# Where the even layer's second to fourth step of modulation weights is projected

## The chip, the cores and the metric

One NeuronCore of a Trainium2 chip runs the whole program. The metric is the device time of one execution in microseconds (us). Engines are called PE (TensorE), DVE (VectorE), ACT (ScalarE), POOL (GpSimd) and SP (SyncE, which issues most weight transfers here); all arithmetic is in float32.

## What is computed

One inference step of a two-layer trunk over T = 384 tokens (128 of a prompt, 256 of a sample), model width 1024. Layer 0 (even) has four mLSTM heads and eight latent-attention heads from one projection, layer 1 (odd) has SSD and DeltaNet heads; both end in a mixture of 32 experts. Each layer is modulated: six vectors of width 1024 for each of two conditions (prompt, sample) come from `silu(c) @ ada_w[l] + ada_b[l]`.

```python
def trunk_layer(x, mod, P, l, ctx):
    sh1, sc1, g1, sh2, sc2, g2 = jnp.split(mod, 6, axis=-1)
    h = rms_norm(x, P['norm_mix'][l]) * (1 + sc1) + sh1
    out, st = even_mixer(h, P, l // 2, ctx)        # layer 0; odd_mixer in layer 1
    x = x + g1 * out
    h = rms_norm(x, P['norm_ffn'][l]) * (1 + sc2) + sh2
    x = x + g2 * hier_moe(h, P, l)

def even_mixer(h, P, e, ctx):
    y = h @ P['w_in_even'][e]
    q, k, v, o, ig, fg, cq, ckv, kpe = split_cols(y, EVEN_SPLIT)
    # mLSTM scan over q, k, v with gates ig, fg, forward and backward
    # latent attention over cq, ckv, kpe and the cached context, eight heads
    out = concat([hm, att]) @ P['w_out_even'][e]
```

The even layer needs shift and scale 1 (parts (0,0), (0,1)) before its projection, the other four parts of layer 0 from its output projection on, and layer 1's six parts later still.

## The kernel before

Tokens lie in three tiles of 128 (`TILES`). The **even projection** (L1027 to L1048) goes through six column blocks of `w_in_even`, called even 0 to even 5: qT and kT (four jobs of 8 matmuls each, 384 wide), then vN, oN, ta (three jobs of 8 matmuls, 512 wide) and tb (176 wide). After vN stand kN's twelve transposes. Then come the mLSTM **scan** in three pairs of units (jobs R, MR, SK, N1, ...), the transposes cqT, kvT and hmT, the attention's own projections (qf, kn, vv), and the **latent attention**: 24 steps (c, h), for each a score matmul `sc`, a row maximum and a scaling on DVE, an exponential on ACT, transposes `pT` on PE and, every second step, `pv`. After it come the output projection (job o) and the experts.

**A modulation part** (l, i) takes two steps on PE. The *row step* `mod_rows` (L1000): 16 matmuls with `silu(c)` stationary against the 1024 by 1024 block of `ada_w`, four column groups side by side (the trace counts two passes for each float32 matmul, so 32). ACT copies the result to `mod_rows`. The *column step* `mod` (L1007): four matmuls that turn it back into columns, after which DVE adds the bias (L1975). A trace row that shows x8 or x32 is one whole step.

Parts (0,0) and (0,1) are projected ahead of the even projection. The other ten are spread over eleven places by `mods_beside`: at place n stands the column step of part n - 1 and the row step of part n. Each engine calls `beside(place)` at the same place of its own order, so the orders of PE, ACT and DVE are all written by hand; the banks of PSUM follow from the list of jobs (eight banks in turn).

**The ring.** All weights up to the output projections go through three slots of 2 MB (`RING`), in the order of `plan_weights`; a part of `ada_w` is two loads, a block of `w_in_even` one. SP issues them in that order. Load n goes to slot n mod 3 and waits until the job that reads load n - 3 has been computed; only load 3 has a place of its own (`landing`). The first four loads are parts (0,0) and (0,1), so even 0 is load 4.

The wait is this line of `load` (L617 and L618), and PE takes a load by `weight`, which waits for its arrival:

```python
                if n > LANDING:
                    sp.wait_ge(*computed(*weights[n - RING][2]))
```

The experts' weights are issued by SP behind all of these; their first loads wait for the attention's last `pv` and for the last `o`.

Of the kernel before, what the change touches and what calls it, by code (L numbers as in the profile page):

```python
# [159 lines left out]
MOD_PARTS = [(l, i) for l in range(2) for i in range(6)]  # L160
MODS_FIRST = 2


def mods_beside():

    places = [("MR", 2 * pair) for pair in range(3)] + [("cqT", 0), ("hmT", 0)]
    places += [("pT", c, h) for c, h in ((0, 1), (0, 6), (1, 2), (1, 6), (2, 2), (2, 6))]
    parts = MOD_PARTS[MODS_FIRST:]
    assert len(places) == len(parts) + 1

    return {place: [("mod", *part) for part in parts[max(n - 1, 0):n]] + [("mod_rows", *part) for part in parts[n:n + 1]]
            for n, place in enumerate(places)}
# [78 lines left out]
def plan_weights():  # L251

    def ada(parts):
        return [("ada", (l, i, half), ("mod_rows", l, i)) for l, i in parts for half in range(2)]

    items = ada(MOD_PARTS[:MODS_FIRST])
    last = [("qT", 3), ("kT", 3), ("vN", 2), ("oN", 2), ("ta", 2), ("tb", 2)]
    items += [("even", n, last[n]) for n in range(6)]
    items += ada(MOD_PARTS[MODS_FIRST:])
    items += [("out", (0, half), ("o", 0, KD - 1)) for half in range(2)]  # L260
    last = [("zs", 2), ("xb", 3), ("xb", 7), ("xb", 11), ("xb", 15), ("xb", 19), ("zg", 2), ("dg",)]
    items += [("odd", n, last[n]) for n in (3, 4, 7, 5, 1, 2, 0, 6)]
    items += [("out", (1, half), ("o", 1, KD - 1)) for half in range(2)]
    return items
# [6 lines left out]
def build(nc, a, o):  # L271
# [7 lines left out]
    with es:  # L279
        sems = {}  # L280

        def S(name):
            if name not in sems:
                sems[name] = es.enter_context(nc.semaphore(name))
            return sems[name]
# [13 lines left out]
        def bank(*job):  # L299
            return psum[:, job_at[job] % BANKS, :]  # L300
# [103 lines left out]
        def carve(n, at=None):  # L404
            if at is None:
                at = used[0]
                used[0] += n
            assert at + n <= room, (at, n, room)
            used[1] = max(used[1], at + n)
            return arena[:, at:at + n]  # L410
# [76 lines left out]
        vN = carve(TILES * 512).rearrange("p (c n) -> p c n", c=TILES)  # L487
# [10 lines left out]
        cqT = carve(3 * T).rearrange("p (k t) -> p k t", k=3)  # L498
# [427 lines left out]
        def _(pe):  # L926
# [3 lines left out]
            def issue(*job):  # L930

                assert jobs[at[0]] == job, (jobs[at[0]], job)
                n = at[0]
                at[0] += 1
                if n >= BANKS:
                    pe.wait_ge(free[n % BANKS], n // BANKS)
                return psum[:, n % BANKS, :]
# [7 lines left out]
            def ready(ins, *job):  # L945
                n = job_at[job] if job else at[0] - 1
                ins.then_inc(full[n % BANKS], 1)
# [4 lines left out]
            def weight(kind, what):  # L952

                n = ring_at[0]
                assert weights[n][0:2] == (kind, what), (weights[n], kind, what)
                ring_at[0] += 1
                if n == LANDING:
                    pe.wait_ge(S("landing_full"), 16)
                    return landing
                ring_count[n % RING] += 32 if (kind, what) == ("odd", 7) else 16  # L960
                pe.wait_ge(S(f"ring{n % RING}_full"), ring_count[n % RING])
                return ring[:, n % RING, :]

            def wview(slot):
                return slot.rearrange("p (k n) -> p k n", k=KD)

            def contract(out, lhs, rhs, n, first_of=None):

                for k in range(n):
                    if first_of == 0:  # L970
                        pe.wait_ge(S("h_even" if k % 2 == 0 else "h_odd"), k // 2 + 1)
                    elif first_of is not None:
                        pe.wait_ge(S("h"), k + 1)
                    ins = mm(out, lhs(k), rhs(k), start=(k == 0), stop=(k == n - 1))  # L974
                return ins

            def tok(c):
                return slice(c * P, (c + 1) * P)
# [48 lines left out]
            for n, name in ((0, "qT"), (1, "kT")):  # L1027
                w = wview(weight("even", n))
                for h in range(4):
                    b = issue(name, h)  # L1030
                    ready(contract(b[:, 0:T], lambda k: w[:, k, h * P:(h + 1) * P], lambda k: hT[:, k, :], KD,
                                   first_of=0 if (n, h) == (0, 0) else None))
            for n, name in ((2, "vN"), (3, "oN"), (4, "ta"), (5, "tb")):
                w = wview(weight("even", n))
                width = 512 if n < 5 else IN_EVEN - 5 * 512
                for c in range(TILES):
                    b = issue(name, c)
                    ready(contract(b[:, 0:width], lambda k: hT[:, k, tok(c)], lambda k: w[:, k, 0:width], KD))
                if n == 2:
                    pe.wait_ge(*taken("kT", 3))  # L1040
                    for c in range(TILES):
                        b = issue("kN", c)
                        for h in range(4):
                            ins = nc.tensor.transpose(b[:, tok(h)], kT[:, h, tok(c)], ident)
                        ready(ins)
# [147 lines left out]
            for n in range(TILES * MLA_H):  # L1193
                c, h = divmod(n, MLA_H)
# [418 lines left out]
        def _(act):  # L1613
# [46 lines left out]
            for h in range(4):  # L1660
                act.wait_ge(*computed("kT", h))
                take(fn(kT[:, h, :], bank("kT", h)[:, 0:T], ACT.Copy), "kT", h)
            for c in range(TILES):
                act.wait_ge(*computed("oN", c))
                take(fn(oS[:, c, :], bank("oN", c), ACT.Sigmoid), "oN", c)

            act.wait_ge(S("log_inputs"), 1)
            done(fn(tf, tf, ACT.Exp, scale=-1.0), "act_own")
            done(fn(tf, tf, ACT.Ln, bias=1.0), "logarithms")
# [76 lines left out]
            for n in range(TILES * MLA_H):  # L1746
                c, h = divmod(n, MLA_H)
# [206 lines left out]
        def _(dve):  # L1954
# [26 lines left out]
            def beside(*job):  # L1981
                for name, l, i in parts_at.get(job, []):
                    if name == "mod":
                        modulation(l, i)
# [23 lines left out]
            for k in range(1, KD, 2):  # L2008
                for j, t0, t1 in SEGS:
                    ins = ts(hT[:, k, t0:t1], hT[:, k, t0:t1], amp[:, 0, 0, k, j:j + 1], modT[:, 0, 0, k, j:j + 1],  # L2010
                             ALU.mult, ALU.add)
                ins.then_inc(S("h_odd"), 1)
            for name, dst in (("vN", vN), ("kN", kN)):
                for c in range(TILES):
                    dve.wait_ge(*computed(name, c))
                    take(v.tensor_copy(dst[:, c, :], bank(name, c)), name, c)
            for c in range(TILES):
                dve.wait_ge(*computed("ta", c))
                take(v.tensor_copy(tail[:, c, 0:512], bank("ta", c)), "ta", c)
# [153 lines left out]
            for n in range(TILES * MLA_H):  # L2173
                c, h = divmod(n, MLA_H)
# [498 lines left out]
```

## Time and profile before

| | us |
|---|---|
| median of 3 runs | 1432.89 |
| lowest and highest run | 1430.74 and 1434.96 |
| the profiled execution | 1432.86 |
| its span, first to last instruction | 1431.0 |

The profile page is of one execution. Its mean granted PE clock is 0.942 of full speed (full is 2.4 GHz; the other level that the rows show is 0.50, 1.2 GHz). In the page, busy time is by engine; the timeline gives start and duration of merged groups of instructions, with the idle time ahead of them and what released it; the table of stretches gives the busy time of PE, PEld (weight loads), DVE, ACT and POOL with instruction counts, then the granted clock, the DMA engines' busy share and GB/s.

### The profile page before, as it was taken

How to read it: one execution, taken by the hardware profiler on the slowest of the kernel's cores; microseconds unless marked ns; L12 is line 12 of the kernel's file. 1: busy time of each engine (PE TensorE's matmuls, PEld its weight loads, DVE VectorE, ACT ScalarE, POOL GpSimd, SP SyncE). 2: the span in 40 equal slices, each digit the busy share in tenths (PEclk: the TensorE clock that was granted, in tenths of full speed). 3: DMA queues.
4: the chain of work that ended last, by engine and by line, in shares of the span. 5: the costliest groups of instructions: out<-in, count | busy, mean ns of one | idle time of the engine just before them, and what ended most of it. 6: DMA issues, size and time to landing. Idle time of an engine off the chain costs nothing. (4 is left out here: it accounts for less than half of the span.)

```text
span 1431.0 us, 16629 instructions
## 1 busy us (share of the span) xinstructions
PE 1265.9 (88%) x6206; PEld 766.0 (54%) x6206; DVE 508.0 (36%) x1061; ACT 357.3 (25%) x755; POOL 112.0 (8%) x136
## 2 busy tenths in 40 slices
PE   6999988989997999789799997989889989988883
PEld 3554776444883333233456546879789833333323
DVE  3000574334143111101555924677772511110114
ACT  2100413334231111111326313442451211111111
POOL 2500010000001111110000001000000011111100
PEclk9999987989998999999999998999999899999996
DMA  9952666367548999997614200010034699999971
GB/s 364 325 209 79 236 137 236 117 226 295 215 169 330 409 416 414 408 411 304 215 59 176 74 15 1 1 30 1 1 119 206 245 352 417 415 417 403 392 312 46
DMA packets 87924, 329.09 MB, mean 230 GB/s; under 512 B 19183, under 2 KB 25497, under 8 KB 66976
## 3 DMA queue, kind: packets, MB, share of 16 engines
q1 hardware_dynamic: 73424, 300.55, 54.3%
q0 software_dynamic: 14416, 27.41, 5.8%
q8 instruction: 54, 0.88, 0.3%
q14 instruction: 30, 0.25, 0.1%
HBM read 320.04 MB, written 29.53 MB: 244 GB/s over the span
## 5 line engine op out<-in xcount | busy, mean ns | idle before, releaser
L974 PE MATMUL psum<-wide,ring 128*128 128x384 f32 x704 | 236.3, 495 | 3.7 <-ACT wide L1654 1.9
L974 PEld LDWEIGHTS psum<-wide,ring 128*128 128x128 f32 x704 | 164.1, 236 | 67.9 <-issue 5.4
L1327 PE MATMUL psum<-arena 128*64 128x512 f32 x568 | 156.6, 607 | 17.5 <-DMA arena<-in_moe_w_up 10.9
L974 PE MATMUL psum<-ring,wide 128*128 128x512 f32 (+2 forms) x336 | 116.1, 507 | 0.0
L1327 PEld LDWEIGHTS psum<-arena 128*64 128x64 f32 x568 | 50.7, 140 | 117.5 <-issue 117.4
L2345 DVE TENSOR_TENSOR arena<-arena,psum 128x256 f32<-128x256 f32 x34 | 14.3, 422 | 270.0 <-ACT arena L1807 270.0
L1068 PE MATMUL psum<-arena 128*128 128x128 f32 x608 | 87.4, 296 | 6.4 <-issue 2.4
L974 PEld LDWEIGHTS psum<-ring,wide 128*128 128x128 f32 x336 | 58.3, 190 | 57.2 <-issue 56.4
L1807 ACT ACTIVATE arena<-psum 128x256 f32<-128x256 f32 x34 | 13.0, 383 | 303.7 <-PE psum L1327 303.6
L1068 PEld LDWEIGHTS psum<-arena 128*128 128x128 f32 x608 | 79.2, 207 | 12.3 <-issue 10.8
L1327 PE MATMUL psum<-ring,arena 128*64 128x512 f32 x320 | 73.7, 615 | 11.4 <-DMA ring<-in_moe_w_up 11.4
L1327 PE MATMUL psum<-wide,arena 128*64 128x512 f32 x160 | 72.2, 605 | 0.0
L838 POOL DMA_INDIRECT arena<-h_rows,slot_token x32 | 32.6, 1020 | 477.1 <-DMA h_rows<-wide 468.0
L2358 DVE TENSOR_SCALAR arena<-psum,share 128x512 f32<-128x512 f32 x34 | 25.5, 751 | 123.7 <-PE psum L1353 123.7
L849 POOL DMA_INDIRECT y_rows<-arena,slot_row x32 | 32.2, 1007 | 384.1 <-DVE arena L2358 360.8
L1353 PE MATMUL psum<-arena 128*64 128x512 f32 x224 | 54.6, 632 | 7.2 <-DVE arena L2349 7.2
L1000 PE MATMUL psum<-ring,sil 128*32 128x512 f32 x368 | 56.2, 739 | 4.1 <-DMA ring<-in_ada_w 4.1
L1327 PEld LDWEIGHTS psum<-ring,arena 128*64 128x64 f32 x320 | 25.0, 142 | 59.1 <-issue 59.1
L2187 DVE SCALAR_TENSOR_TENSOR xT<-psum,modT,xT 128x128 f32<-128x128 f32 x64 | 23.8, 413 | 86.4 <-PE psum L974 74.2
L2474 DVE SCALAR_TENSOR_TENSOR arena<-arena,colsT 128x388 f32<-128x388 f32 x80 | 49.8, 623 | 2.8
L1310 PEld LDWEIGHTS psum<-cst,arena 128*128 128x128 f32 x256 | 28.8, 146 | 39.2 <-issue 39.2
L1310 PE MATMUL psum<-cst,arena 128*128 128x128 f32 x256 | 36.7, 289 | 13.1 <-DMA arena<-h_rows,slot_token 13.1
(520 smaller groups left out, 1758.5 us busy)
## 6 DMA issues: line engine op xcount, KB each, us to landing
ring<-in_ada_w SPq DMA_DIRECT2D x23, 2048.0 KB, 13.2
arena<-in_moe_w_gate SPq DMA_DIRECT2D x24, 1024.0 KB, 13.3
arena<-in_moe_w_up SPq DMA_DIRECT2D x24, 1024.0 KB, 20.3
arena<-in_moe_w_down SPq DMA_DIRECT2D x24, 1024.0 KB, 23.3
ring<-in_moe_w_gate SPq DMA_DIRECT2D x20, 1024.0 KB, 15.1
ring<-in_moe_w_up SPq DMA_DIRECT2D x20, 1024.0 KB, 20.1
ring<-in_moe_w_down SPq DMA_DIRECT2D x20, 1024.0 KB, 21.8
ring<-in_w_in_odd SPq DMA_DIRECT2D x7, 2048.0 KB, 8.2
```

What stands on the lines that cost most here:

```text
L838: pool.indirect_dma_start(out=hrow[u], out_offset=None, in_=h_dram, in_offset=bass.IndirectOffsetOnAxis(ap=slot_token[:, n:n + 1].bitcast( ...
L849: pool.indirect_dma_start(out=y_dram[l], out_offset=bass.IndirectOffsetOnAxis(ap=slot_row[:, n:n + 1].bitcast(U32), axis=0), in_=yrow[u], ...
L974: ins = mm(out, lhs(k), rhs(k), start=(k == 0), stop=(k == n - 1))
L1000: ins = mm(b[at_:at_ + 32, :], sil[:, 4 * half + k, :], w[half][:, k, parity::2], start=(k == 0), stop=(k == 3), tile_position=(0, at_))
L1068: ins = mm(b[:, h * width:(h + 1) * width], lhs(h), rhs(h), start=True, stop=True)
L1310: ins = nc.tensor.transpose(psum[:, k // 4, tok(k % 4)], hrow[q % 2][:, tok(k)], ident)
L1327: ins = mm(psum[half, 2 + s, :].rearrange("p (w f) -> p w f", w=2), hg[s][:, k, half], gate_up_of(UNITS[q][h], k), start=(k == 0), stop=(k ...
L1353: ins = mm(psum[half, 5 + n, :], act_s[s][:, j, half], down_of(UNITS[q][h], j)[:, 512 * n:512 * n + 512], start=(j == 0), stop=(j == 1), t ...
L2187: ins = stt(xT[:, m, t0:t1], bank(name, l, m)[:, t0:t1], modT[:, l, part, m, j:j + 1], xT[:, m, t0:t1], ALU.mult, ALU.add)
L2345: tt(act_n[q % 2], sgs, psum[:, 2 + q % 2, FF:2 * FF], ALU.mult).then_inc(S(f"{kind}act"), 1)
L2358: ts(yrow[q % 2][:, 512:D], psum[:, 6, :], share[:, q:q + 1], None, ALU.mult).then_inc(S(f"{kind}yb"), 1)
L2474: ins = stt(conv[:, i, :], cin[:, i, w:w + COUT], wcol[w], conv[:, i, :], ALU.mult, ALU.add)
```

## The change

`mods_beside` gets other places. Three row steps, of parts (0,2), (0,3) and (0,4), and the first two column steps now stand ahead of vN, oN and ta in the even projection; all later parts move forward by three places, and of six places in the attention three are left, at steps (0,6), (1,4) and (2,2). `plan_weights` follows: two loads of `ada_w` now stand ahead of each of even 2, even 3 and even 4. PE, ACT and DVE call `beside` at the new places.

```diff
@@ -163,8 +163,8 @@
 
 def mods_beside():
 
-    places = [("MR", 2 * pair) for pair in range(3)] + [("cqT", 0), ("hmT", 0)]
-    places += [("pT", c, h) for c, h in ((0, 1), (0, 6), (1, 2), (1, 6), (2, 2), (2, 6))]
+    places = [("vN", 0), ("oN", 0), ("ta", 0)] + [("MR", 2 * pair) for pair in range(3)] + [("cqT", 0), ("hmT", 0)]
+    places += [("pT", c, h) for c, h in ((0, 6), (1, 4), (2, 2))]
     parts = MOD_PARTS[MODS_FIRST:]
     assert len(places) == len(parts) + 1
 
@@ -255,8 +255,12 @@
 
     items = ada(MOD_PARTS[:MODS_FIRST])
     last = [("qT", 3), ("kT", 3), ("vN", 2), ("oN", 2), ("ta", 2), ("tb", 2)]
-    items += [("even", n, last[n]) for n in range(6)]
-    items += ada(MOD_PARTS[MODS_FIRST:])
+    between = MOD_PARTS[MODS_FIRST:MODS_FIRST + 3]
+    for n in range(6):
+        if 2 <= n < 5:
+            items += ada(between[n - 2:n - 1])
+        items += [("even", n, last[n])]
+    items += ada(MOD_PARTS[MODS_FIRST + 3:])
     items += [("out", (0, half), ("o", 0, KD - 1)) for half in range(2)]
     last = [("zs", 2), ("xb", 3), ("xb", 7), ("xb", 11), ("xb", 15), ("xb", 19), ("zg", 2), ("dg",)]
     items += [("odd", n, last[n]) for n in (3, 4, 7, 5, 1, 2, 0, 6)]
@@ -1031,6 +1035,7 @@
                     ready(contract(b[:, 0:T], lambda k: w[:, k, h * P:(h + 1) * P], lambda k: hT[:, k, :], KD,
                                    first_of=0 if (n, h) == (0, 0) else None))
             for n, name in ((2, "vN"), (3, "oN"), (4, "ta"), (5, "tb")):
+                beside(name, 0)
                 w = wview(weight("even", n))
                 width = 512 if n < 5 else IN_EVEN - 5 * 512
                 for c in range(TILES):
@@ -1660,10 +1665,13 @@
             for h in range(4):
                 act.wait_ge(*computed("kT", h))
                 take(fn(kT[:, h, :], bank("kT", h)[:, 0:T], ACT.Copy), "kT", h)
+            beside("vN", 0)
+            beside("oN", 0)
             for c in range(TILES):
                 act.wait_ge(*computed("oN", c))
                 take(fn(oS[:, c, :], bank("oN", c), ACT.Sigmoid), "oN", c)
 
+            beside("ta", 0)
             act.wait_ge(S("log_inputs"), 1)
             done(fn(tf, tf, ACT.Exp, scale=-1.0), "act_own")
             done(fn(tf, tf, ACT.Ln, bias=1.0), "logarithms")
@@ -2010,10 +2018,13 @@
                     ins = ts(hT[:, k, t0:t1], hT[:, k, t0:t1], amp[:, 0, 0, k, j:j + 1], modT[:, 0, 0, k, j:j + 1],
                              ALU.mult, ALU.add)
                 ins.then_inc(S("h_odd"), 1)
+            beside("vN", 0)
             for name, dst in (("vN", vN), ("kN", kN)):
                 for c in range(TILES):
                     dve.wait_ge(*computed(name, c))
                     take(v.tensor_copy(dst[:, c, :], bank(name, c)), name, c)
+            beside("oN", 0)
+            beside("ta", 0)
             for c in range(TILES):
                 dve.wait_ge(*computed("ta", c))
                 take(v.tensor_copy(tail[:, c, 0:512], bank("ta", c)), "ta", c)
```

PE's order through the even projection, before (L974 is the projection, L1044 kN's transposes, L1063 the scan's first spread R):

```order
L974 MATMUL psum<-wide,ring 128x384 x64
L974 MATMUL psum<-ring,wide 128x512 x24
L1044 MATMUL psum<-cst,arena 128x128 x12
L974 MATMUL psum<-ring,wide 128x512 x48
L974 MATMUL psum<-ring,wide 128x176 x24
L1057 MATMUL psum<-cst,rows 128x128
L1051 MATMUL psum<-small,cst 128x12 x2
L1053 MATMUL psum<-small,cst 128x24
L1063 MATMUL psum<-cst,small 128x128 x8
L1000 MATMUL psum<-ring,sil 32x512 x16
```

Nothing but kN stands between the blocks here; the first row step follows the scan's first spread.

PE's order from the same place after (L978 is the projection, L1049 kN, L1004 a row step, L1011 a column step):

```order
L978 MATMUL psum<-wide,ring 128x384 x64
L1004 MATMUL psum<-ring,sil 32x512 x16
L978 MATMUL psum<-ring,wide 128x512 x24
L1049 MATMUL psum<-cst,arena 128x128 x12
L1011 MATMUL psum<-cst,mod_rows 128x4 x4
L1004 MATMUL psum<-ring,sil 32x512 x16
L978 MATMUL psum<-ring,wide 128x512 x24
```

A row step now follows kT, and a column and a row step follow kN; the same two rows stand again between oN and ta, and tb follows ta as before.

SP's order of ring loads, before (`in_w_in_even` are blocks of the projection, `in_ada_w` halves of a part):

```order
L642 DMA ring<-in_ada_w 128x4x1024 x3
L642 DMA arena<-in_ada_w 128x4x1024
L642 DMA ring<-in_w_in_even 128x8x512 x5
L642 DMA ring<-in_w_in_even 128x8x176
L642 DMA ring<-in_ada_w 128x4x1024 x20
L642 DMA ring<-in_w_out_even 128x4x1024 x2
```

All six blocks go out here ahead of the ten parts that follow.

The same loads after:

```order
L646 DMA ring<-in_w_in_even 128x8x512 x2
L646 DMA ring<-in_ada_w 128x4x1024 x2
L646 DMA ring<-in_w_in_even 128x8x512
L646 DMA ring<-in_ada_w 128x4x1024 x2
L646 DMA ring<-in_w_in_even 128x8x512
L646 DMA ring<-in_ada_w 128x4x1024 x2
L646 DMA ring<-in_w_in_even 128x8x512
L646 DMA ring<-in_w_in_even 128x8x176
L646 DMA ring<-in_ada_w 128x4x1024 x14
```

Six loads of `ada_w` moved from behind the projection's blocks to between them, two ahead of each of even 2, even 3 and even 4.

PE's order at the start of the latent attention, before (L1175 scores, L1204 pT, L1186 pv):

```order
L1175 MATMUL psum<-arena 128x128 x3
L1204 MATMUL psum<-cst,arena 128x128
L1175 MATMUL psum<-arena 128x128
L1007 MATMUL psum<-cst,mod_rows 128x4 x4
L1000 MATMUL psum<-ring,sil 32x512 x16
L1204 MATMUL psum<-cst,arena 128x128
L1175 MATMUL psum<-arena 128x128
L1186 MATMUL psum<-arena 64x128 x2
```

The first of the six places stands behind the second score matmul that follows pT.

And after (L1180 scores, L1209 pT, L1191 pv):

```order
L1180 MATMUL psum<-arena 128x128 x3
L1209 MATMUL psum<-cst,arena 128x128
L1180 MATMUL psum<-arena 128x128
L1209 MATMUL psum<-cst,arena 128x128
L1180 MATMUL psum<-arena 128x128
L1191 MATMUL psum<-arena 64x128 x2
```

The column and row step behind the second pT are gone; the next ones stand further on, ahead of step (0,6), as one of three places.

## Rows read from the trace of the kernel before

**Rows 1.** The page's first part: engines' busy time, share and instructions.

```profile
PE 1265.9 (88%) x6206; PEld 766.0 (54%) x6206; DVE 508.0 (36%) x1061; ACT 357.3 (25%) x755; POOL 112.0 (8%) x136
```

**Rows 2.** PE's timeline, projection: start, duration, engine, line, operation, count, [idle before].

```profile
41.92 43.21 PE L974 MATMUL psum<-wide,ring 128*128 128x384 f32 x128 [1.87 <-ACT wide L1654]
84.97 20.76 PE L974 MATMUL psum<-ring,wide 128*128 128x512 f32 x48
105.56 1.47 PE L1044 MATMUL psum<-cst,arena 128*128 128x128 f32 x12
106.88 48.53 PE L974 MATMUL psum<-ring,wide 128*128 128x512 f32 x144
```

**Rows 3.** Table of stretches, oN: length, busy times, clock, DMA share, GB/s.

```profile
106.00:127.00 21.00, 21.00 (x57) 9.81 (x56) 2.60 (x4) 2.48 (x3) 0.00 (x0) 1.00 0.18 35
```

**Rows 4.** Timeline of SyncE's queue, even projection loads (even 3 first, then even 4).

```profile
64.52 41.78 SPq L642 DMA_DIRECT2D ring<-in_w_in_even  x3
...
85.16 0.54 SPq L642 DMA_DIRECT2D ring<-in_w_in_even  x1
```

**Rows 5.** Table of stretches: steps between heads (two of five, and sum).

```profile
302.43:310.42 7.99, 7.38 (x43) 3.39 (x42) 1.33 (x6) 0.28 (x1) 0.00 (x0) 0.79 0.84 323
...
331.18:337.28 6.10, 5.79 (x42) 3.02 (x41) 0.92 (x4) 0.28 (x1) 0.00 (x0) 1.00 0.93 361
...
sum 36.81, PE 35.31 PEld 15.91 DVE 5.38 ACT 1.72 POOL 0.00; mean PE 7.06 PEld 3.18 DVE 1.08 ACT 0.34 POOL 0.00
```

**Rows 6.** Table of stretches: attention's start, four heads, the last two heads.

```profile
284.58:288.89 4.31, 1.61 (x10) 1.44 (x10) 2.02 (x10) 2.33 (x6) 0.00 (x0) 0.92 0.00 0
...
337.28:344.06 6.78, 5.95 (x48) 3.81 (x44) 4.45 (x13) 5.52 (x14) 0.00 (x0) 1.00 0.84 297
...
360.06:364.70 4.64, 3.30 (x21) 2.23 (x22) 0.76 (x3) 0.98 (x2) 0.00 (x0) 0.50 0.01 2
```

**Rows 7.** Timeline of PE: two pv with no part between them.

```profile
327.07 0.88 PE L1186 MATMUL psum<-arena 128*64 128x128 f32 x12 [0.49 <-ACT arena L1754]
...
330.38 0.88 PE L1186 MATMUL psum<-arena 128*64 128x128 f32 x12 [0.33 <-ACT arena L1754]
```

**Rows 8.** Timeline of PE: a column step and a row step in the scan.

```profile
177.46 1.93 PE L1007 MATMUL psum<-cst,mod_rows 128*128 128x4 f32 x8
179.31 3.83 PE L1000 MATMUL psum<-ring,sil 128*32 128x512 f32 x32
```

**Rows 9.** DMA issues at 64.52, 85.16, 148.27, 351.50: KB, us to landing.

```profile
ring<-in_w_in_even SPq DMA_DIRECT2D x1, 2048.0 KB, 20.6
...
ring<-in_w_in_even SPq DMA_DIRECT2D x1, 2048.0 KB, 8.2
...
ring<-in_ada_w SPq DMA_DIRECT2D x1, 2048.0 KB, 8.5
...
ring<-in_w_out_even SPq DMA_DIRECT2D x1, 2048.0 KB, 7.7
```

**Rows 10.** Table of stretches: qT's first four microseconds.

```profile
42.00:46.00 4.00, 4.00 (x8) 2.13 (x9) 1.11 (x4) 2.40 (x6) 4.00 (x9) 0.57 1.01 335
```

**Rows 11.** Timeline of PE: the same groups in scan pairs one and two.

```profile
162.97 2.05 PE L1063 MATMUL psum<-cst,small 128*128 128x128 f32 x16
164.86 1.95 PE L1068 MATMUL psum<-arena 128*128 128x128 f32 x16
...
186.82 3.78 PE L1063 MATMUL psum<-cst,small 128*128 128x128 f32 x16 [3.68 <-DVE small L2062]
190.39 3.02 PE L1068 MATMUL psum<-arena 128*128 128x128 f32 x16
```

**Rows 12.** Timeline of DVE: neg_m of the first and second scan pair.

```profile
162.74 0.17 DVE L2062 TENSOR_SCALAR small<-small 128x8 f32<-128x8 f32 x1
...
186.60 0.17 DVE L2062 TENSOR_SCALAR small<-small 128x8 f32<-128x8 f32 x1
```

## Prediction

> **What bounds the kernel now.** I read the page first: TensorE (PE) is busy for 88% of the span [rows 1], so the question is what PE waits for in the two stretches that the change touches. The timeline of PE through the even layer's projection shows four rows on end with no idle time inside them, from the start of qT to the end of tb [rows 2]. So every matmul put in there lengthens that stretch by its whole duration, and every wait comes on top. The table of stretches says that the DMA engines stand mostly idle meanwhile, at 0.18 of their time while oN runs [rows 3]: what protects PE is not the rate of the loads but their lead. Before, the slots of the ring are refilled two blocks ahead: even 4 goes out when kT has ended, and is needed after vN and oN, at 106.88 + 20.76 = 127.6 us, 42 us later [rows 2, 4].
>
> The latent attention is bound otherwise. Four heads take 6.78 us, for two of them pv follows pv after 3.31 us, and the parts between heads stand by themselves: a column step (L1007) and a row step (L1000) take 6.10 to 7.99 us [rows 5 to 7]. Do they hide anything, so that heads would run slower without them? The pair of heads that follows a part is no quicker than the pair after it: 330.38 less 327.07 is 3.31 us, and the four heads with the part's lead in them take 6.78 us, or twice 3.39 [rows 6, 7]. So a part taken out of the attention gives its own time back.
>
> **The part that is moved in.** Three row steps and two column steps now stand in the projection (three row steps since each needs its own two ring loads; the column step of the third goes to the first scan pair). At the full clock a row step takes 3.83 us and a column step 1.93 us [rows 8]: 3 x 3.83 + 2 x 1.93 = **15.4 us**, all of it on PE's path. ScalarE's copy of the rows and VectorE's addition stand at the same places in their orders, and both engines wait for PE there, so I cost them at nothing; if that cover failed, a copy and an add would be below a microsecond each.
>
> **The waits it adds.** This is the term that decides. Load n of the ring waits for the job that reads load n - 3. In the new order two modulation loads stand ahead of even 2, even 3 and even 4 each, so even 2 may go out only when kT has ended (its slot held even 1), even 3 only when vN has ended, even 4 only when oN has ended. SyncE stands at that wait with the next modulation loads behind it; those have time. So from the end of one block to the start of the next there is at least one whole load. The row nearest to this is even 4 itself, issued at 85.16 us as the only load on the queue, at kT's end: 8.2 us to landing [rows 4, 9]. Two other loads of this size alone took 7.7 and 8.5 us [rows 9]. What covers it:
> - kT to vN: one row step. 8.2 - 3.83 = 4.4 us of wait.
> - vN to oN: kN's transposes, 1.3 us (105.56 to 106.88 [rows 2]), a column step, a row step: 7.1 us. 8.2 - 7.1 = 1.1 us.
> - oN to ta: a column and a row step, 5.76 us. 8.2 - 5.76 = 2.4 us.
>
> Together **7.9 us**; with 7.7 us a load it is 6.4, with 8.5 it is 8.8. Is the first row step itself late? Its second half takes the queue place that even 3 has now, issued at 64.5 us and 20.6 us under way [rows 9], which is at 85.1, when kT ends; a little later would only use up wait that is there anyway. Even 2 then shares the DMA engines from 89 us with the two modulation loads behind it, which could cost some tenths; I leave that to the range.
>
> The Trainium skill's page "DMA: Bandwidth & Descriptors", section "Anatomy of one DMA", fits a transfer as some 2.0 us plus its bytes over 436 GB/s, which for these 2.1 MB makes an estimate of 6.8 us. This trace has 7.7 to 8.5 us for it [rows 9], and I keep the rows; by the page's fit the waits would be 4.0 us in place of 7.9, and the whole sum about +2.6.
>
> **The clock after the waits.** Dense projection work has already started once after a short idle time: after 1.87 us before qT the granted clock is 0.57 of full speed over the next 4.0 us, that is the 1.2 GHz level for part of it and 0.43 x 4.0 = 1.7 us lost [rows 2, 10]. After the scan's 3.68 us of idle the next two groups took 3.78 and 3.02 us, where the same groups take 2.05 and 1.95: 2.8 us lost [rows 11]. I take 1.7 us after the 4.4 us wait and 1.7 us after the 2.4 us wait, nothing after the 1.1 us one: **3.4 us**; bounds 1.7 and 6.2 (2.8 + 1.7 + 1.7).
>
> **The first scan pair** gets a column step that it did not have: **+1.9 us**. Could it be free? VectorE has neg_m ready at 162.9 us, just when PE's row step ends there, so PE has no wait that could take it up [rows 11, 12]. In the second pair PE waits until VectorE's neg_m at 186.8 us [rows 12], but VectorE's queue ahead of it hangs on PE's work of the first pair and moves with it. Bounds 0 and 2.4. The other scan places, cqT and hmT keep one column and one row step each, of later parts: 0.
>
> **The part that goes away.** Six places between heads become three: three row steps and three column steps leave the attention. Five full places take 36.81 us together, 7.36 us on the mean, clock losses and waits for the ring included [rows 5]; three of them are **22.1 us**. The cheapest price is 3 x 6.10 = 18.3 us. The dearest is 3 x 7.99 = 24.0, and if the last two heads, at 0.50 of the clock now after the last place, ran like the others up to 4.64 - 3.39 = 1.2 us more [rows 6]: 25.2. What could be late next is the heads' own chain, and it is what the 3.31 us show.
>
> **Sum**: 15.4 + 7.9 + 3.4 + 1.9 - 22.1 = **+6.5 us**. The experts' loads hang on the attention's end and on out's end, so all behind it shifts by this. The profiled execution took 1432.86 us with a span of 1431.0; the median of the runs is 1432.89, so I add to that: 1439.4 us, slower by 0.45%. About 0.3%, or 4.3 us, is what a measurement of this kernel can tell from no change.
>
> **Rivals.**
> - *The clock holds through the short waits*, or the dear places are the ones that leave: without the 3.4 us the sum is +3.1, with three places at 7.99 it is +4.6. Against it: both waits of more than 1.8 us that the rows show in dense stretches are followed by the lower level [rows 2, 10, 11]. It gives 1436.0 us, within 0.3%. Chance 0.24.
> - *The loads are hidden after all* and the kernel is faster: the idle DMA engines in the projection land each block within its cover. Then waits and clock losses are zero, 15.4 + 1.9 - 22.1 = -4.8, and 1428.1 us, faster by 0.33%. It decides from a landing time of 3.8 us before vN and 5.8 us before ta; each microsecond below 8.2 takes about 3 us off the sum, which with the clock loss gone crosses zero near 7.1 us. Against it: no load of this size landed in under 7.7 us [rows 9]. Chance 0.06. The Trainium skill's page "Perfetto Trace Analysis", section "Optimization Strategy", speaks for this one: stretches with different limits may gain by being interleaved, and the projection has idle DMA where the attention has not.
> - *Dearer*: the lower clock lasts longer (2.8 us after the first wait, 1.7 after both others: 6.2), the heads, now in runs of six without a part, fall to 0.50 of the clock as the last two did [rows 6], so that the attention gives back 20.0 us, half way to its cheapest price. 15.4 + 8.8 + 6.2 + 1.9 - 20.0 = +12.3, 1445.2 us. Chance 0.16.
> - That the change does not do what it says can be ruled out: the orders of PE and SyncE show the three steps and the loads where they are named.
>
> **How the numbers follow.** The forecast has 0.54; its own range is 1436 to 1443 us, and 0.06 of its chance lies below 1437.2. Slower by over 0.3%: 0.48 + 0.16 = 0.64. Within 0.3%: 0.24 + 0.06 = 0.30. Faster: 0.06. The bounds of the terms give 15.4 + 6.4 + 1.7 + 0 - 25.2 = -1.7 and 15.4 + 8.8 + 6.2 + 2.4 - 18.3 = +14.5. The range takes the lower bound nearly whole and leaves out the top of the dear case: 1432 to 1446.
>
> **What would show it.** Right: in the new trace PE has an idle time before vN, oN and ta whose releaser is the ring's DMA, about 4.4, 1.1 and 2.4 us; the stretch from the end of kT to the end of tb grows from 70.4 us (84.97 to 155.41 [rows 2]) by about 26.7; the granted clock drops at the start of vN; the attention shrinks from 80.1 us (284.58 to 364.70 [rows 6]) to about 58; the loads of even 2 to even 4 each go out at the end of the block before. Wrong: loads that land in 7 us or less, a projection without idle time, heads that slow down from 3.31 us a pair once they stand alone, or a change in time behind the attention that the shift does not explain.

## The result and the profile after

The changed kernel took 1442.05 us (median of four runs, 1436.74 to 1443.72); the kernel before, beside it, 1432.22. The ratio is 1.0061, with a 95% interval of 1.0034 to 1.0087. A second comparison with twelve runs, told below, gave 1.0029 (1.0007 to 1.0051). The change makes the kernel slower by some 0.3 to 0.6%.

PE is busy for 2.9 us longer than before, with as many instructions, at the same 88% [rows 1]:

```profile
PE 1268.8 (88%) x6206; PEld 765.0 (53%) x6206; DVE 508.0 (35%) x1061; ACT 357.4 (25%) x755; POOL 112.6 (8%) x136
```

PE's timeline of the changed kernel through the even projection, the answer to [rows 2] (L978 is the projection, L1004 a row step, L1011 a column step; start, duration, and in brackets the idle time before and what ended it):

```profile
41.16 43.19 PE L978 MATMUL psum<-wide,ring 128*128 128x384 f32 x128 [1.86 <-ACT wide L1659]
84.27 3.86 PE L1004 MATMUL psum<-ring,sil 128*32 128x512 f32 x32
92.59 22.41 PE L978 MATMUL psum<-ring,wide 128*128 128x512 f32 x48 [4.46 <-DMA ring<-in_w_in_even]
114.83 1.47 PE L1049 MATMUL psum<-cst,arena 128*128 128x128 f32 x12
116.14 1.92 PE L1011 MATMUL psum<-cst,mod_rows 128*128 128x4 f32 x8
117.99 3.81 PE L1004 MATMUL psum<-ring,sil 128*32 128x512 f32 x32
123.69 20.87 PE L978 MATMUL psum<-ring,wide 128*128 128x512 f32 x48 [1.89 <-DMA ring<-in_w_in_even]
144.39 1.80 PE L1011 MATMUL psum<-cst,mod_rows 128*128 128x4 f32 x8
146.12 3.81 PE L1004 MATMUL psum<-ring,sil 128*32 128x512 f32 x32
154.19 29.49 PE L978 MATMUL psum<-ring,wide 128*128 128x512 f32 x96 [4.26 <-DMA ring<-in_w_in_even]
```

Where four rows stood on end, PE now waits three times for the ring: 4.46 us before vN, 1.89 before oN, 4.26 before ta. From the end of kT to the end of tb it takes 99.4 us (84.27 to 183.68) instead of 70.4.

SyncE's queue in the same kernel, the answer to [rows 4], and the time from issue to landing of even 2, even 3 and even 4, which answers to [rows 9]:

```profile
84.37 0.55 SPq L646 DMA_DIRECT2D ring<-in_w_in_even  x1
...
115.03 0.55 SPq L646 DMA_DIRECT2D ring<-in_w_in_even  x1
...
144.58 5.95 SPq L646 DMA_DIRECT2D ring<-in_w_in_even  x2
```

```profile
ring<-in_w_in_even SPq DMA_DIRECT2D x1, 2048.0 KB, 8.2
...
ring<-in_w_in_even SPq DMA_DIRECT2D x1, 2048.0 KB, 8.6
...
ring<-in_w_in_even SPq DMA_DIRECT2D x1, 2048.0 KB, 9.6
```

The last row of the queue is even 4 and, behind it, even 5. Each of the three blocks goes out within 0.1 us of the end of the block before it and lands 8.2 to 9.6 us later. In the kernel before, even 4 went out when kT had ended, 42 us ahead of its use.

The table of stretches of the changed kernel (length, busy times of PE, PEld, DVE, ACT, POOL, then granted clock, DMA share, GB/s): the first 4 us of vN and of ta, the first scan pair, and the attention, to be held against [rows 6] and [rows 10]:

```profile
92.59:96.60 4.01, 4.01 (x6) 1.89 (x7) 0.00 (x0) 0.00 (x0) 0.00 (x0) 0.61 1.02 380
154.19:158.20 4.01, 4.01 (x6) 1.86 (x7) 0.00 (x0) 0.00 (x0) 0.00 (x0) 0.63 1.00 311
185.51:205.74 20.23, 18.48 (x152) 15.43 (x153) 12.54 (x32) 9.22 (x29) 0.00 (x0) 1.00 0.81 304
311.03:369.24 58.21, 50.83 (x307) 29.80 (x308) 28.60 (x100) 30.04 (x86) 0.00 (x0) 0.82 0.31 109
```

After the two long waits the clock is at its lower level for part of the next 4 us; after the wait of 1.89 us oN runs in 20.87 us, as it does without a wait. The first scan pair is 1.9 us longer than in the kernel before (18.36 us there, from 157.23 to 175.59), and the attention takes 58.21 us, 21.9 less than the 80.12 of before.

In this profiled pair the changed kernel is 0.7 us ahead when kT ends, pays 29.0 + 1.9 us, gains 3.7 us between the first scan pair and the queries' projection in work that was not touched, and gets 21.9 back in the attention: 4.5 us behind at the attention's end (369.24 against 364.70), 3.9 at the end of the span. The untouched 3.7 us differ from execution to execution: that stretch takes 74.87 us in the kernel before, 71.16 here, 72.74 in the second execution of the changed kernel and 74.66 in the one with only even 5 held. A part is the granted clock after the same wait of 3.7 us in the second scan pair: the two groups behind it took 3.78 and 3.02 us before [rows 11] and 2.05 and 1.95 here. The second execution is 8.8 us behind at the attention's end.

### The profile page after: what moved, and what is told of

It is laid out like the page before. It is cut to its first block and busy times, and to the rows that moved or that the text cites. A ratio compares the mean times of both kernels' runs of the same rounds, so it can differ in the third digit from the quotient of the medians.

```text
span 1434.9 us, 16629 instructions
## 1 busy us (share of the span) xinstructions
PE 1268.8 (88%) x6206; PEld 765.0 (53%) x6206; DVE 508.0 (35%) x1061; ACT 357.4 (25%) x755; POOL 112.6 (8%) x136
## 5 line engine op out<-in xcount | busy, mean ns | idle before, releaser
L978 PE MATMUL psum<-wide,ring 128*128 128x384 f32 x704 | 238.2, 498 | 3.9 <-ACT wide L1659 1.9
L978 PEld LDWEIGHTS psum<-wide,ring 128*128 128x128 f32 x704 | 165.2, 238 | 68.7 <-issue 6.9
L1332 PE MATMUL psum<-arena 128*64 128x512 f32 x568 | 160.2, 618 | 16.3 <-DMA arena<-in_moe_w_up 9.6
L978 PE MATMUL psum<-ring,wide 128*128 128x512 f32 (+2 forms) x336 | 120.7, 521 | 10.6 <-DMA ring<-in_w_in_even 10.6
L978 PEld LDWEIGHTS psum<-ring,wide 128*128 128x128 f32 x336 | 60.4, 199 | 71.7 <-issue 57.7
L1073 PE MATMUL psum<-arena 128*128 128x128 f32 x608 | 85.6, 292 | 7.8 <-DVE arena L2090 3.7
L1358 PE MATMUL psum<-arena 128*64 128x512 f32 x224 | 53.9, 625 | 7.2 <-DVE arena L2360 7.2
L1004 PE MATMUL psum<-ring,sil 128*32 128x512 f32 x368 | 51.5, 682 | 1.4 <-DMA arena<-in_ada_w 0.8
L1315 PE MATMUL psum<-cst,arena 128*128 128x128 f32 x256 | 36.7, 289 | 10.9 <-DMA arena<-h_rows,slot_token 10.9
## 6 DMA issues: line engine op xcount, KB each, us to landing
ring<-in_ada_w SPq DMA_DIRECT2D x23, 2048.0 KB, 13.4
```

The source lines that it names most:

```text
L1004: ins = mm(b[at_:at_ + 32, :], sil[:, 4 * half + k, :], w[half][:, k, parity::2], start=(k == 0), stop=(k == 3), tile_position=(0, at_))
L1073: ins = mm(b[:, h * width:(h + 1) * width], lhs(h), rhs(h), start=True, stop=True)
L1315: ins = nc.tensor.transpose(psum[:, k // 4, tok(k % 4)], hrow[q % 2][:, tok(k)], ident)
L1332: ins = mm(psum[half, 2 + s, :].rearrange("p (w f) -> p w f", w=2), hg[s][:, k, half], gate_up_of(UNITS[q][h], k), start=(k == 0), stop=(k ...
L1358: ins = mm(psum[half, 5 + n, :], act_s[s][:, j, half], down_of(UNITS[q][h], j)[:, 512 * n:512 * n + 512], start=(j == 0), stop=(j == 1), t ...
```

## Experiments

The theory: the loss is the ring's lead. Two loads ahead of each block push that block's load to the end of the block before. Rivals: PE's work for the steps is what costs; or the projection has no room for more loads, however they are placed.

**The changed kernel again**, in more runs, timed together with the next three.

> The changed kernel as it is, timed against the kernel before in more rounds, with a second profile. If the prediction's terms are the whole story, the waits before vN, oN and ta come out near 4.5, 1.9 and 4.3 us again, and the difference lies between 5 and 12 us; what differs between two profiles of it should then be the granted clock in the scan, by some 2 to 4 us. If the spread of its runs (1436.7 to 1443.7) has another cause, the waits for the ring or the attention differ between the two profiles by that much.

Measured: 1437.68 us against 1433.6, ratio 1.0029 (1.0007 to 1.0051). Its waits are 4.49, 2.36 and 4.20 us, the stretch from kT's end to tb's end 101.7 us. The medians differ by 4.1 us, just under the expected 5 to 12.

**One load a part instead of two.**

```diff
-            items += ada(between[n - 2:n - 1])
+            items += ada(between[n - 2:n - 1])[:1]
...
+                    if (l, i) in MOD_PARTS[MODS_FIRST:MODS_FIRST + 3]:
+                        w = [weight("ada", (l, i, 0)).rearrange("p (k n) -> p k n", k=4)] * 2
```

> Each of the three parts moved into the projection uses one ring load in place of two (its row step reads the first half twice, so these three parts are not what the reference has); PE's instructions are the same. With one load between two blocks, load n - 3 of even 2 is even 0, one block earlier. Theory (the ring's lead): no idle time before vN, oN and ta, no lower clock there, so 10.6 + 3.4 = 14 us less than the changed kernel, about 1428 us, which is 4 us faster than before. Rival (the steps themselves and contention of the transfers are what costs): some wait stays, and it ends within 5 us of the changed kernel, 1437 us or more.

Measured: 1425.75 us, ratio 0.9947 (0.9923 to 0.997); 11.9 us under the changed kernel timed with it. PE's timeline of this kernel, with the same steps as above:

```profile
84.08 3.80 PE L1007 MATMUL psum<-ring,sil 128*32 128x512 f32 x32
87.81 20.87 PE L978 MATMUL psum<-ring,wide 128*128 128x512 f32 x48
108.52 1.47 PE L1052 MATMUL psum<-cst,arena 128*128 128x128 f32 x12
109.83 1.92 PE L1014 MATMUL psum<-cst,mod_rows 128*128 128x4 f32 x8
111.68 3.80 PE L1007 MATMUL psum<-ring,sil 128*32 128x512 f32 x32
115.42 20.87 PE L978 MATMUL psum<-ring,wide 128*128 128x512 f32 x48
...
141.62 28.03 PE L978 MATMUL psum<-ring,wide 128*128 128x512 f32 x96
```

All three waits are gone and so are both clock losses, with PE's work unchanged: 85.6 us for the stretch. So the price of the steps alone is 15.2 us, and the other 13.8 us of the changed kernel's stretch come from the second load of each part. SyncE's queue shows the lead restored: even 2 goes out at 63.54 us here, even 4 at 115.55, 26 us ahead of ta. Half of the added data is gone as well, so this run alone doesn't tell the lead from the amount; the halves below do.

**A quarter of the row steps, both loads kept.**

```diff
+                    steps = 1 if (l, i) in MOD_PARTS[MODS_FIRST:MODS_FIRST + 3] else 4
-                    for k in range(4):
+                    for k in range(steps):
```

> The three row steps in the projection do a quarter of their matmuls (4 of 16; these three parts are wrong), the ring loads stay as in the changed kernel. Theory (the load sets the gap between blocks): the gaps from kT to vN, vN to oN and oN to ta stay at 8.2 to 9.8 us each, idle time takes the place of the 3 x 2.9 us of matmuls, and the time stays within 2 us of the changed kernel, 1440 to 1444 us; the clock may fall a little longer. Rival (PE's work in the projection is the price): 8.6 us less, about 1433 us.

Measured: 1440.56 us, ratio 1.0058 (1.0037 to 1.0078). PE's timeline:

```profile
84.72 1.11 PE L1005 MATMUL psum<-ring,sil 128*32 128x512 f32 x8
93.13 22.51 PE L978 MATMUL psum<-ring,wide 128*128 128x512 f32 x48 [7.30 <-DMA ring<-in_w_in_even]
...
125.31 23.48 PE L978 MATMUL psum<-ring,wide 128*128 128x512 f32 x48 [5.57 <-DMA ring<-in_w_in_even]
```

8.2 us of PE's work are gone and the waits are 8.0 us longer, 18.6 in all: vN still begins 8.4 us after kT ends. oN, whose wait is now 5.57 us, takes 23.48 us, so the clock falls there too. The rival that PE's work is the cost falls: in the first gap the load sets the time, and the step hides in it. The median is 2.9 us over the changed kernel's, a little more than the expected 2; the two intervals overlap.

**The three parts left out.**

```diff
+    return {place: [one for one in some if one[1:] not in parts[:3]] for place, some in every.items()}
...
-            items += ada(between[n - 2:n - 1])
+            pass
```

> The changed kernel without the three parts in the projection: neither their loads nor their row and column steps are there (those parts of the modulation are constants, so the result is not the reference's). The attention has its three places as in the changed kernel. Theory: the projection is as long as before (70.4 us), the attention takes about 58 us in place of 80.1, and the whole is 22 us faster than before, about 1410 us. Rival (heads that stand alone in runs of six slow down, or the gain is lost behind the attention): 1414 us or more.

Measured: 1405.57 us, ratio 0.9813 (0.9776 to 0.985); span 28.5 us under the kernel before, where 22 were expected. Its attention, in the table of stretches:

```profile
283.70:342.85 59.15, 51.06 (x305) 29.70 (x306) 28.58 (x100) 30.04 (x86) 0.00 (x0) 0.83 0.32 107
```

At the attention's end it is 21.9 us ahead of the kernel before (342.85 against 364.70), with a projection of 70.4 us as there. Of these, 0.7 us were there when kT ended; the attention itself is 21.0 us shorter (59.15 against 80.12), and that is the worth of three places, without any cost. The other 6.6 us lie behind the attention, where constants stand in place of modulation. What makes them is not shown, so they are not counted; in the other kernels the part behind the attention runs from 4.9 us shorter to 3.3 us longer than before.

**TensorE kept busy in the waits.**

```diff
+                        keep_busy(b, 4 if n in (2, 4) else 0)
+                        w = wview(weight("even", n))
```

> The changed kernel, with four matmuls of 128 x 512 on constants put into the first PSUM bank of blocks vN and ta, ahead of the wait for the ring; the block's own first matmul overwrites them, so the result is the same. Theory (the two falls of the granted clock to about 0.61, at 92.6 and 154.2 us, come from TensorE standing still in the waits of 4.46 and 4.26 us): with the gap filled, vN takes 20.9 us in place of 22.4 to 22.6 and ta with tb 28.0 in place of 29.5 to 31.1, the waits recorded before them fall below 3 us because the filler stands in them, the blocks still begin at the same moment, and the median is 3 to 4 us under the changed kernel's: about 1434. Rival (the clock falls for another reason, or the filler delays the block as much as it saves): the blocks keep their 22.5 and 30, and the median stays at 1437 to 1438 or goes above it.

Measured: 1435.39 us, ratio 1.0012 (0.9995 to 1.003). PE's timeline (L947 is the filler):

```profile
89.32 3.70 PE L947 MATMUL psum<-cst 128*128 128x512 f32 x8
93.84 20.87 PE L978 MATMUL psum<-ring,wide 128*128 128x512 f32 x48 [0.82 <-DMA ring<-in_w_in_even]
...
149.14 3.70 PE L947 MATMUL psum<-cst 128*128 128x512 f32 x8
153.24 28.03 PE L978 MATMUL psum<-ring,wide 128*128 128x512 f32 x96 [0.40 <-DMA ring<-in_w_in_even]
```

vN and ta with tb take 20.87 and 28.03 us, as without any wait: the clock's price is 1.5 us after each of the two long waits (22.41 and 29.49 in the changed kernel), and it comes from PE standing still. The stretch is 95.7 us, 3.7 less than in the changed kernel. The ratio is 0.0017 below that of the changed kernel's second comparison, which the two intervals can't tell from nothing; the durations decide.

**Even 5 held back.**

```diff
+                if (kind, what) == ("even", 5):
+                    sp.wait_ge(ring_full[2], 80)
```

> The changed kernel, with the issue of even 5, and of all that stands behind it on SyncE, held until even 4 has landed. Theory (even 4 took 9.6 us instead of 8.2 to 8.6 because even 5, with its short rows, was issued 5.4 us behind it and shares the 16 engines): even 4 lands in 8.2 to 8.6 us, the wait before ta falls from 4.2 to 2.8 to 3.2, and nothing waits for even 5 because it still has the length of ta, about 21 us; the median is 1 us under the changed kernel's, which 3 rounds hardly tell, so the wait and the landing decide. Rival (the third load is longer for another reason): even 4 keeps 9.6 and the wait keeps 4.2.

Measured: 1440.86 us, ratio 1.0046 (1.0026 to 1.0066), the wait before ta 4.12 us, even 4 in 9.4 us. The theory on even 5 falls. The table of stretches over that one load, from its issue to its landing, with nothing behind it on the queue (the last three columns are clock, DMA share and GB/s):

```profile
145.58:147.00 1.42, 1.42 (x7) 1.42 (x7) 0.00 (x0) 0.60 (x1) 0.00 (x0) 1.00 0.05 7
147.00:152.50 5.50, 3.92 (x33) 1.03 (x33) 0.17 (x1) 0.60 (x1) 0.00 (x0) 1.00 1.00 353
152.50:155.05 2.55, 0.00 (x1) 0.01 (x1) 0.00 (x0) 0.00 (x0) 0.00 (x0) 1.00 0.18 63
```

The load has 1.4 us almost without bytes, 5.5 us at 353 GB/s, and then 2.5 us in which the engines are at 0.18 of their time and move the last 0.16 MB. Even 4 in the kernel before, which took 8.2 us, has the same first two parts (49 GB/s for 1.42 us, 342 for 5.50) and then 1.3 us to its landing. So that tail, not a neighbour, is what makes this load longer. From 153.1 to 154.6 us the share is 0.06, the time of one of the 16 engines. What holds the last bytes was not tried and stays open.

**Two parts in halves, one load and half a row step ahead of each of vN, oN, ta and tb.**

```diff
+    at_place = {("vN", 0): [("mod_rows", *parts[0])], ("oN", 0): [("mod_half", *parts[0])],
+                ("ta", 0): [("mod", *parts[0]), ("mod_rows", *parts[1])], ("tb", 0): [("mod_half", *parts[1])]}
...
+        if n >= 2:
+            items += [(*between[n - 2][0:2], read_by[n - 2])]
+        items += [("even", n, last[n])]
```

> The kernel before, with two parts instead of three moved beside the even layer's projection, and each split so that one ring load of 2.1 MB and half a row step lie ahead of each of vN, oN, ta and tb; no two of a part's loads follow each other, so an even load is again issued while the block before last is computed. The first scan pair keeps the extra column step; four places are left in the attention. Theory (the cost in the projection is the ring's lead, not the work): no wait for the ring before vN, oN, ta and tb above 0.5 us, the stretch from the end of kT to the end of tb 70.4 + 9.6 (two parts' row steps of 3.8 and one column step of 1.9) = 80 us, the first pair +1.9, the attention shorter by two of its six steps, about 2/3 of the 21.9 us that leaving out three gave, 14.7: 3 us under the kernel before, 1430 to 1431. Rival (the engines' share of DMA is what runs out, so each load delays the blocks however it is placed): waits of 2 to 4 us before two or three blocks, and a median 3 to 6 us over the kernel before.

Measured: 1428.06 us against 1434.44, ratio 0.9968 (0.9943 to 0.9993). PE's timeline (L981 the projection, L1010 half a row step):

```profile
84.63 2.01 PE L1010 MATMUL psum<-ring,sil 128*32 128x512 f32 x16
86.56 20.87 PE L981 MATMUL psum<-ring,wide 128*128 128x512 f32 x48
...
108.67 2.00 PE L1010 MATMUL psum<-ring,sil 128*32 128x512 f32 x16
110.61 20.87 PE L981 MATMUL psum<-ring,wide 128*128 128x512 f32 x48
```

No wait, no clock loss, 80.5 us for the stretch where 80 were expected. Even 4 takes 10.9 us from issue to landing here, longer than in the changed kernel, and costs no wait, as it goes out 24 us ahead of ta. Four more loads in the projection add no wait when they stand one by one, so the rival of no room for loads falls too, for four; six one by one were not tried. The kernel's own terms, 10.1 in the projection, 1.7 in the first pair and 13.4 less in the attention, make -1.6 us, where 3 less were expected and the medians differ by 6.4; the rest is not accounted for.

**The same, with the attention's first place at head 0.**

```diff
-    rest += [("pT", c, h) for c, h in ((0, 6), (1, 2), (1, 6), (2, 2))]
+    rest += [("pT", c, h) for c, h in ((0, 0), (0, 6), (1, 4), (2, 2))]
```

> As the kernel with the halves, but the attention's four places are its head 0 of row block 0, head 6 of block 0, head 4 of block 1 and head 2 of block 2: the first stands where TensorE waits 2.7 us for the first softmax, and where the granted clock is at half after it. Theory: the step fills an idle stretch, costs 3 to 5 us less there than between later heads, and the median is 6 to 8 us under the kernel before, about 1426; it would be the fastest of the kernels with the reference's result. Rival (the row step of 3.8 to 5.4 us still delays the chain of heads by its whole length): the same as the kernel with the halves, 1430 to 1431.

Measured: 1426.77 us, ratio 0.9947 (0.9922 to 0.9971). The attention of the kernel with halves, from its table of stretches, and then of this one:

```profile
299.86:366.60 66.74, 58.66 (x345) 32.84 (x346) 28.77 (x101) 30.59 (x87) 0.00 (x0) 0.82 0.44 158
```

```profile
294.29:357.61 63.32, 56.95 (x344) 32.15 (x344) 28.77 (x101) 30.64 (x87) 0.00 (x0) 0.84 0.47 167
```

3.4 us are gained in the attention, inside the expected 3 to 5. The later places differ as well, with (1, 4) in place of (1, 2) and (1, 6), so this pair alone does not show that the first place is the cause; the next run does. Against the halves alone the medians differ by 1.3 us, less than the intervals can tell.

**The first place alone, in the kernel before**, and then the last kernel again.

```diff
-    places += [("pT", c, h) for c, h in ((0, 1), (0, 6), (1, 2), (1, 6), (2, 2), (2, 6))]
+    places += [("pT", c, h) for c, h in ((0, 0), (0, 6), (1, 2), (1, 6), (2, 2), (2, 6))]
```

> The kernel before with one edit: the first of the six steps in the attention stands beside head 0 of row block 0 instead of head 1. Nothing is moved into the projection. Theory (a step costs less where TensorE stands idle for 2.7 us before the first softmax result, and brings the clock back earlier): the attention is 3 to 4 us shorter, 76 to 77 us, as it was 3.4 us shorter between the two kernels with halves (66.7 and 63.3); median 3 to 4 us under the kernel before. Rival (the 3.4 us between those two was chance): 80 us, and no difference.

Measured: 1430.26 us against 1433.02, ratio 0.9977 (0.996 to 0.9994); the attention 74.66 us, 5.5 shorter, more than the expected 3 to 4, and the median 2.8 us lower, a little less. So the first place does shorten the attention by itself.

> The kernel with halves and the first place at head 0, again, on the chip of this call, as the one to compare the next with: ratio to the kernel before 0.992 to 0.997, as it was 0.9947.

Measured: 1426.22 us, ratio 0.9939 (0.9918 to 0.9961), with 61.5 us of attention.

**One step ahead of the small rope matmul.**

```diff
+            beside("kpR")
             b = issue("kpR")
             pe.wait_ge(*taken("kpT"))
...
-            beside("hmT", 0)
```

> As that kernel, with one more place changed: the step that stood behind the small matmul of the rope part (which waits 3.96 us for ScalarE's copy) stands ahead of it, so that its column and row steps of 7 us fill that wait. Theory: the wait of 3.9 to 4.0 us before the small matmul disappears, the stretch from the first transposes behind the scan to the queries' projection shrinks by about 4 us, from 15.9 to about 12, and the median is 3 to 4 us under the kernel with halves: about 1423, the fastest. Rival (ScalarE, which copies the row step's result behind the copy that the small matmul waits for, is what the stretch hangs on): the wait moves to the transposes behind it, and nothing is gained.

Measured: 1424.74 us, ratio 0.9924 (0.9901 to 0.9948), the lowest median, but not for the reason given. PE's timeline there (L1033 column step, L1026 row step, L1160 the small matmul):

```profile
250.99 2.03 PE L1033 MATMUL psum<-cst,mod_rows 128*128 128x4 f32 x8 [3.62 <-DVE modT L2004]
253.51 5.55 PE L1026 MATMUL psum<-ring,sil 128*32 128x512 f32 x32 [0.49 <-DMA ring<-in_ada_w]
258.99 0.61 PE L1160 MATMUL psum<-arena,cst 32*32 32x256 f32 x2
```

The wait has moved to the column step, which waits for VectorE's addition of the part before, and that stands in VectorE's queue behind the scaling of the scan's output (3.24 us, up to 250.73). The stretch from the first transposes behind the scan to the queries' projection takes 16.0 us where it took 15.7 in the kernel it was to beat: nothing gained, and the theory falls, in another way than its rival said. Its 1.5 us lower median lies within both intervals. The kernels with halves and the first place at head 0 beat the kernel before, and by their ratios to it the changed one too.

## Why the prediction was right or wrong, point by point

The direction and the size held; one term, the waits, lay outside its own bounds.

- *Steps moved in*, 15.4 us: 3.86 + 1.92 + 3.81 + 1.80 + 3.81 = 15.2. Right.
- *Waits for the ring*, 4.4, 1.1 and 2.4 us, 7.9 together, at most 8.8: measured 4.46, 1.89 and 4.26, 10.6 together, and 11.1 and 10.5 in the two other executions of the same order. The places, the releaser and the moment of issue are as told; the mis-sized term is the load, which I took at 8.2 us three times over. Even 2 took 8.2, even 3 8.6, even 4 9.6, which is 1.8 of the 2.7 us; the rest is mostly cover, as the timeline's rows overlap by 0.1 to 0.2 us where I added their durations. The bounds of 7.7 to 8.5 were those of three rows, and too narrow: with the quarter steps even 3 took 9.6 and even 4 8.3 at the same two places. That even 2 shares the engines with the loads behind it cost nothing. The Trainium skill's fit ("DMA: Bandwidth & Descriptors", "Anatomy of one DMA — SWDGE (gpsimd) path", 2.0 us and bytes over 436 GB/s) gave an estimate of 6.8 us. That section states it for transfers issued from GpSimd, and these are issued from SyncE; they took 8.1 to 9.6 us in the three waits of these runs, with 353 GB/s over the middle 5.5 us of one of them and 2.5 us of tail.
- *Clock after the waits*, 3.4 us, none after the short one: 1.5 + 1.5 = 3.0, none after 1.89 us, and 0 with the waits filled. Right in size in this execution; in the second one of the changed kernel the loss is 1.7 after vN's wait and 3.1 after ta's. That nothing follows the short wait is luck in part: it was taken at 1.1 us and came out at 1.89 and 2.36, no shorter than the 1.87 us before qT by which the term was sized, and yet oN starts at a clock of 1.00. So the argument from the two waits of more than 1.8 us, both followed by the lower level, did not carry over to this one.
- *First scan pair*, +1.9: 20.23 - 18.36 = 1.87. Right.
- *Attention*, -22.1: -21.9 in the changed kernel, and -21.0 with the three parts left out. Two pv with no part between them are 3.32 us apart (335.25 and 338.57), so the heads hide nothing, as said. The dear rival's fall of the clock did come, in the first heads (0.50 from 314.6 to 327.6 us, into the next row step). The attention as a whole still gave back what was forecast; the last pv, at half clock before (1.55 us), takes 0.88.
- *The sum*, +6.5: the measured terms give 15.2 + 10.6 + 3.0 + 1.9 - 21.9 = +8.8, the medians +9.8, +4.1 and +6.4 (the last for the kernel with even 5 held). 2.7 us too little in the waits is within what these comparisons leave open, and that the medians lie on both sides of +6.5 owes something to scatter. That "all behind it shifts by this" is not borne out to the microsecond: the part behind the attention is 0.6 us shorter than before in one execution of the changed kernel, 4.9 shorter in the second and 1.3 longer with even 5 held, so that spans 3.9 us longer stand beside 4.5 and 8.8 us at the attention's end.
- *Rivals*: the clock did not hold, and holding it takes the loss to where a measurement hardly tells it. Hidden loads, the rival for faster, needed a landing within 3.8 and 5.8 us; none came near. What makes them hidden is the lead: with one load a part, half the data, the kernel is 0.5% faster than before, and with halves, at full data, 0.3%. On this the Trainium skill has two sentences, in "Perfetto Trace Analysis", "Optimization Strategy": interleaving regimes may pay, and the same gap repeating on the engine that should be saturated can mean that there is not enough room for the next tile, by the count of buffers or the size of tiles. The trace fits the second (waits of 4.46, 1.89 and 4.26 us, one releaser, three ring slots; more slots were not tried), and the halves agree with the first (ratio 0.9968).

## What to carry to other kernels

Before work with its own loads is put between blocks that share a ring, count slots: with n slots, load k goes out when load k - n is done with, so each extra load ahead of a block takes one block's time from its lead, and two of them on a ring of three leave none. Idle DMA time in a stretch is no sign that more loads are free there; spread one by one, four of them cost no wait; in pairs, six cost 14 us of waits and clock. And where a load sets a gap, work put into the gap is free and work taken out of it gains nothing, as the quarter steps show.

## What the runs showed of the hardware

The same load of 2.1 MB, even 4 issued at the end of oN with nothing ahead of it, took 9.6 and 9.5 us in the two executions of the changed kernel, 9.4 with even 5 held and with TensorE kept busy, and 8.3 with the quarter steps; in the one with even 5 held the last 2.5 us ran at 63 GB/s. And untouched work changes its time with the granted clock: the stretch from the queries' projection to the first scores took 34.12 us at a clock of 1.00 in the kernel before, and 37.46 us at 0.91 in the kernel with only the attention's first place moved, as these rows of the two tables of stretches show:

```profile
250.46:284.58 34.12, 33.27 (x107) 13.59 (x105) 10.97 (x16) 13.67 (x20) 0.00 (x0) 1.00 0.31 122
```

```profile
250.30:287.76 37.46, 36.61 (x106) 14.20 (x104) 10.97 (x16) 13.71 (x20) 0.00 (x0) 0.91 0.29 111
```

In the second, too, the clock is 1.00 at the start of the stretch, up to 268.0 us; then it falls, with PE busy all the while, and is 0.50 from 270.1 to 272.0 us and 1.00 again from 276.0 on. Such 3 us steps are as large as half the effect under study, so here a term has to be read from its own stretch, not from the end of one execution.
